# A decoder block on eight cores: own tokens and rotations copied on chip, norm2 as columns, key tiles between c/u parts, the best expert gathered first

### What is the reference?

```python
def reference(x, ...):                       # x: (1, 512, 1024) float32
    xn = rms_norm(x, norm1_g)
    b, c, u, q, k, v, g_conv, g_attn = split(xn @ w_in)       # w_in: 1024 x 8192
    y_conv = (b * causal_dwconv3(c * u)) @ w_out_conv
    y_attn = diff_attention(rope(q), rope(k), v) @ w_out_attn # 8 heads, two maps of 64 each
    h = x + (sigmoid(g_conv) * y_conv + sigmoid(g_attn) * y_attn) @ w_o
    h = h + peer_ffn(rms_norm(h, norm2_g))
    return rms_norm(h, final_norm_g)

def peer_ffn(xn, ...):                       # 8 heads, 16 experts for each token and head
    q = (xn @ w_q).reshape(B, S, 8, 2, 128)
    t1, i1 = top_k(q[..., 0, :] @ keys1.T, 16)     # 128 keys on each side
    t2, i2 = top_k(q[..., 1, :] @ keys2.T, 16)
    top, ix = top_k(all sums of t1 and t2, 16)
    experts = i1[ix // 16] * 128 + i2[ix % 16]
    act = gelu(xn . u_tab[experts]) * softmax(top)
    return sum over experts of act * v_tab[experts]
```

### Which lines change?

`xT_own` (the turned rows of the own 64 tokens and two more) is no longer loaded but copied by GpSimd from `xT_raw`. The cosines and sines of the keys' rotation are loaded once for 32 partitions and copied by GpSimd to the other 96; the sign of the sines comes in as a factor. The gain of norm2 is loaded as columns (`g2`) and applied as `hgT` is written, so `hg` is gone and half of `rows`. Key tile 5 is computed after part 1 of c/u, key tiles 6 and 7 one place earlier, and `k` part 3 is loaded before `c` and `u` part 3. The gated sum is formed on VectorE and turned once. In `route(0)` the first expert is formed straight from the two best keys and gathered before the other 15 are known. The own rows for the dots (`x_dup`) are made from `hgT` with 16 matmuls. The diff is cut to its core; declarations and the host's packing are left out.

```diff
 WO_PARTS = (0, 2, 1, 3)
-LOADS = chunks("k", [0, 1, 2]) + [(n, i) for i in range(CHUNKS) for n in "cu"]
-LOADS += chunks("k", [3]) + chunks("b") + chunks("q") + chunks("gc") + chunks("ga")
+LOADS = chunks("k", [0, 1, 2]) + [(n, i) for i in range(3) for n in "cu"]
+LOADS += chunks("k", [3]) + [("c", 3), ("u", 3)] + chunks("b") + chunks("q") + chunks("gc") + chunks("ga")
 LOADS += chunks("co", [0, 1]) + chunks("v") + chunks("co", [2, 3]) + chunks("ao") + chunks("wo", WO_PARTS)
...
-CONST = {"ident": P, "fold": OWN, "pair": P, "ext": P, "iota": TOPK, "cos": HD // 2, "sin": HD // 2}
-PARAM = {"g1": DC, "conv": DC * KCONV, "subln": P, "lam": 4 * HD, "keys": 2 * NKEY}
+CONST = {"sign": 1, "ident": P, "fold": OWN, "pair": P, "ext": P, "iota": TOPK, "cos": HD // 2, "sin": HD // 2}
+PARAM = {"g1": DC, "g2": DC, "conv": DC * KCONV, "subln": P, "lam": 4 * HD, "keys": 2 * NKEY}
...
         iota_b = sb("iota_b", [P, TOPK], BF16)
-        rows_sb = sb("rows_sb", [P, 2, HALF])
+        rows_sb = sb("rows_sb", [P, HALF])
         h_sb = sb("h_sb", [P, HALF])
...
                 if (name, part) == ("k", 2):
-                    sp.dma_start(rope_sb[:], rope_k).then_inc(rope_in, 16)
-                    sp.dma_start(xT_own[:], x_turned_own).then_inc(x_own_in, 16)
+                    sp.dma_start(rope_sb[0:HD // 2], rope_k).then_inc(rope_in, 16)
                 if (name, part) == ("u", 0):
...
+            for c in range(DC):
+                pool.wait_ge(xT_in[[c in feats for feats in X_PARTS].index(True)], 16)
+                pool.tensor_copy(xT_own[:, c], xT_raw[:, c, 0:EXT]).then_inc(own_turned, 1)
+            pool.wait_ge(own_turned, DC)
+            pool.wait_ge(rope_in, 16)
+            for q in range(1, 4):
+                if q > 1:
+                    pool.wait_ge(rope_spread, q - 1)
+                pool.tensor_copy(rope_sb[q * HD // 2:(q + 1) * HD // 2], rope_sb[0:HD // 2]).then_inc(rope_spread, 1)
...
             for s in range(SLOTS - LAST):
-                if s == 0:
-                    pool.wait_ge(expert_ready, 1)
+                if s <= 1:
+                    pool.wait_ge(expert_ready, s + 1)
                 elif s == TOPK // 2 or s % TOPK == 0:
-                    pool.wait_ge(expert_ready, s // TOPK + 2)
+                    pool.wait_ge(expert_ready, s // TOPK + 3)
                 if UV_SLOTS <= s < GSLOTS:
...
             act.activation(std[:], stat[:], ACT.Sqrt, scale=1.0 / D, bias=eps[:, 0:1]).then_inc(n1_std, 1)
+            split_hi(4)
             rotate(0)
-            split_hi(4)
             rotate(1)
...
             rotate(4)
+            rotate(5)
+            split_hi(6)
+            split_hi(7)
...
                 copy(u_halo[at:at + HALO], bank[at + OWN // 2:at + OWN // 2 + HALO, HALO_BANK]).then_inc(halo_out, 1)
-            rotate(5)
...
                      bank[:, b].rearrange("p (j h t) -> p j h t", j=J, h=2)[:, :, :, src]).then_inc(cuT_out, 1)
-            split_hi(6)
-            split_hi(7)
+            rotate(6)
             act.wait_ge(w_used, sec_done("b"))
             copy(b_sb[:], bank[:, 6]).then_inc(b_out, 1)
-            rotate(6)
             rotate(7)
...
-            act.wait_ge(hg_ready, 2)
-            act.activation(junk_a[:, 0:HALF], bank[:, 2], ACT.Square, accum_out=stat[:, 0:1]).then_inc(h_sq, 1)
-            copy(h_sb[:], bank[:, 2]).then_inc(h_ready, 1)
+            act.wait_ge(h_ready, 2)
+            act.activation(junk_a[:, 0:HALF], h_sb[:], ACT.Square, accum_out=stat[:, 0:1]).then_inc(h_sq, 1)
             act.wait_ge(h_sum, 1)
...
                     dve.wait_ge(xT_hi_done, c + 1)
+                    dve.wait_ge(own_turned, c + 1)
                     v.scalar_tensor_tensor(xT_lo[:, c], xT_raw[:, c], g1[:, c:c + 1], xT_hi[:, c].bitcast(F32),
...
             split_lo(4)
-            dve.wait_ge(x_own_in, 16)
+            dve.wait_ge(own_turned, DC)
             own.after(v.tensor_tensor(xT_own[:], xT_own[:], g1.unsqueeze(2).to_broadcast([P, DC, EXT]), ALU.mult))
...
                 .then_inc(own_ready, 1)
-            dve.wait_ge(rope_in, 16)
-            for k in range(2):
-                v.tensor_tensor(rope_sb[:, k], rope_sb[:, k], bank[:, 7], ALU.mult).then_inc(rope_ready, 1)
+            dve.wait_ge(rope_spread, 3)
+            v.tensor_tensor(rope_sb[:, 0], rope_sb[:, 0], bank[:, 7], ALU.mult).then_inc(rope_ready, 1)
+            v.scalar_tensor_tensor(rope_sb[:, 1], rope_sb[:, 1], sin_sign, bank[:, 7], ALU.mult, ALU.mult)\
+                .then_inc(rope_ready, 1)
...
             rotate(4)
+            rotate(5)
+            split_lo(6)
+            split_lo(7)
...
                 v.tensor_tensor(cu_halo[at], bank[at, HALO_BANK], u_halo[at], ALU.mult).then_inc(halo_ready, 1)
-            rotate(5)
             convolve()
-            split_lo(6)
-            split_lo(7)
             rotate(6)
...
             dve.wait_ge(w_used, sec_done("co"))
-            v.tensor_tensor(mix_b[:], bank[:, 4], sgc[:], ALU.mult).then_inc(mix_b_ready, 1)
+            own.after(v.tensor_tensor(mix_b[:], bank[:, 4], sgc[:], ALU.mult))
             dve.wait_ge(w_used, sec_done("ao"))
             for cols in PIECES:
-                v.tensor_tensor(mix_a[:, cols], bank[:, 5, cols], sga[:, cols], ALU.mult).then_inc(mix_a_ready, 1)
+                own.after(v.tensor_tensor(mix_a[:, cols], bank[:, 5, cols], sga[:, cols], ALU.mult))
+                v.tensor_tensor(mix_a[:, cols], mix_a[:, cols], mix_b[:, cols], ALU.add).then_inc(mix_ready, 1)
...
             for cols in PIECES:
-                v.tensor_tensor(hg[:, cols], bank[:, 2, cols], rows_sb[:, 0, cols], ALU.mult).then_inc(hg_ready, 1)
+                v.tensor_copy(h_sb[:, cols], bank[:, 2, cols]).then_inc(h_ready, 1)
             for k, cols in enumerate(PIECES):
                 dve.wait_ge(hgT_mm, k + 1)
-                v.tensor_copy(hgT[:].rearrange("p j h t -> p (j h t)")[:, cols], bank[:, HGT_BANKS[k], cols])\
+                v.tensor_tensor(hgT[:, 2 * k:2 * k + 2],
+                                bank[:, HGT_BANKS[k], cols].rearrange("p (j h t) -> p j h t", j=2, h=2),
+                                g2[:, 2 * k:2 * k + 2].unsqueeze(3).to_broadcast([P, 2, 2, OWN]), ALU.mult)\
                     .then_inc(hgT_ready, 1)
...
                 done = [own.mark(v.max(tval[:, c, 0:8], src[c])) for c in range(2)]
+                if u == 0:
+                    for c in range(2):
+                        own.wait(done[c])
+                        found = own.mark(v.max_index(tidx[:, c, 0:8], tval[:, c, 0:8], src[c]))
                 for c in range(2):
...
                     done[c] = own.mark(v.max(tval[:, c, 8:16], spare[:, c]))
-                v.max_index(tidx[:, 0, 0:8], tval[:, 0, 0:8], src[0])
+                if u == 0:
+                    own.wait(found)
+                    v.scalar_tensor_tensor(expert[:, 0, 0:1], tidx[:, 0, 0:1], float(NKEY), tidx[:, 1, 0:1],
+                                           ALU.mult, ALU.add).then_inc(expert_ready, 1)
+                else:
+                    v.max_index(tidx[:, 0, 0:8], tval[:, 0, 0:8], src[0])
                 own.wait(done[1])
...
                 v.max_index(tidx[:, 0, 8:16], tval[:, 0, 8:16], spare[:, 0])
-                v.max_index(tidx[:, 1, 0:8], tval[:, 1, 0:8], src[1])
+                if u:
+                    v.max_index(tidx[:, 1, 0:8], tval[:, 1, 0:8], src[1])
                 placed = own.mark(v.max_index(tidx[:, 1, 8:16], tval[:, 1, 8:16], spare[:, 1]))
...
                 if u == 0:
-                    decode(u, 0, 8)
+                    decode(u, 1, 8)
                 own.after(v.match_replace(cand2[:], cval[:, 0:8], sums, LOW))
...
             dve.wait_ge(f_sq, 1)
-            own.after(v.tensor_tensor(o_gain[:], bank[:, 1], rows_sb[:, 1], ALU.mult))
+            own.after(v.tensor_tensor(o_gain[:], bank[:, 1], rows_sb[:], ALU.mult))
             dve.wait_ge(f_std, 1)
...
                 project_halo(part)
-            keys(5)
+                if part == 1:
+                    keys(5)
+            keys(6)
             pe.wait_ge(cu_ready, 1)
...
             project("b", 6, own_x)
-            keys(6)
+            keys(7)
             pe.wait_ge(b_out, 1)
...
             turn(7, b_sb).then_inc(bT_mm, 1)
-            keys(7)
             project("q", 6, own_x)
...
-            def turn_add(src, k, first):
-
-                for j in (2 * k, 2 * k + 1):
-                    last = pe.matmul(turned(MIX_BANKS[k])[:, j], src[:, j * P:(j + 1) * P], ident,
-                                     start=first and j == 2 * k, stop=not first and j == 2 * k + 1)
-                return last
-
-            pe.wait_ge(mix_b_ready, 1)
-            for k in range(2):
-                turn_add(mix_b, k, True)
             project_part("ao", 2, 5, turned_lhs(attnT))
...
             for k in range(2):
-                pe.wait_ge(mix_a_ready, k + 1)
-                turn_add(mix_a, k, False).then_inc(mT_mm, 1)
```

(37 more changed lines are left out.)

### What did one profiled run look like?

One profiled execution on the slowest core, in us unless ns is written; L12 is line 12 of the kernel. 1 busy time (PEld: TensorE's weight loads), 2 busy tenths in 40 slices (PEclk: granted clock), 3 DMA queues, 4 the chain that ended last, 5 costly groups with the idle time before them and its releaser, 6 DMA issues.

```text
span 410.3 us, 3600 instructions; the slowest of 8 cores (404.5 to 410.3 us)
## 1 busy us (share of the span) xinstructions
PE 286.1 (70%) x1298; PEld 130.8 (32%) x1298; DVE 192.2 (47%) x478; ACT 92.4 (23%) x170; POOL 62.4 (15%) x70
## 2 busy tenths in 40 slices
PE   6999979999889999998607190909235642356554
PEld 3776216473226774334304020202001110011111
DVE  2627932724570002025910699996443444434554
ACT  3687803332345112010001303020000000000002
POOL 0000000000000000000772152515133322400000
PEclk9999999999999999988855666666676667866678
DMA  7999999899999999998899999999999999999992
GB/s 207 296 314 337 334 323 331 291 282 329 325 343 323 333 329 338 339 325 279 221 313 327 339 334 325 331 335 335 328 331 324 335 331 330 334 329 335 335 325 81
DMA packets 20178, 128.79 MB, mean 314 GB/s; under 512 B 2368, under 2 KB 2368, under 8 KB 5824
## 3 DMA queue, kind: packets, MB, share of 16 engines
q0 software_dynamic: 9504, 67.11, 49.4%
q1 hardware_dynamic: 9936, 60.39, 45.1%
q10 hardware_dynamic: 720, 1.05, 0.9%
HBM read 128.29 MB, written 0.26 MB: 313 GB/s over the span
## 4 chain that ended last, share of the span: by engine, by line
DMA 44%; PE 28%; DVE 13%; another core or an unknown queue 5%; ACT 4%; issue 4%; SPq 2%; POOL 0%; DVEq 0%; ACTq 0%; POOLq 0%
DMA uv<-in_experts,expert 20%; DMA ring<-in_weights 12%; DMA uv<-in_experts,last_rows 12%; PE bank L962 6%; DVE junk_d L915 4%; PE bank L1218 4%; PE bank L983 4%; PE bank L984 3%; PE bank L985 3%; PE bank L1250 2%; PE bank L1150 2%; ACT k_rot L457 2%; DVE kw_lo L662 1%; SPq L408 1%
## 5 line engine op out<-in xcount | busy, mean ns | idle before, releaser
L1250 PE MATMUL bank<-uv,spread 128*64 128x512 f32 x172 | 60.6, 862 | 68.0 <-DVE spread L926 68.0
L428 POOL DMA_INDIRECT uv<-in_experts,expert x41 | 38.7, 945 | 259.7 <-DVE expert L857 194.4
L915 DVE CUSTOM_DVE_ANT_0 junk_d<-uv,bank 128x1024 bf16<-128x1024 f32 x43 | 52.5, 1221 | 43.6 <-DMA uv<-in_experts,expert 40.8
L1250 PEld LDWEIGHTS bank<-uv,spread 128*64 128x64 f32 x172 | 15.5, 193 | 111.4 <-DVE spread L926 82.7
L962 PE MATMUL bank<-ring,xT_own 128*64 128x512 f32 x192 | 44.5, 600 | 4.5 <-DMA ring<-in_weights 4.5
L1250 PE MATMUL bank<-ring,spread 128*64 128x512 f32 x84 | 28.7, 838 | 20.9 <-DVE spread L926 20.9
L620 ACT ACTIVATE hid<-dots,rs 128x4 f32<-128x4 f32 (+2 forms) x20 | 5.9, 296 | 148.3 <-DVE dots L915 148.3
L915 DVE CUSTOM_DVE_ANT_0 junk_d<-ring,bank 128x1024 bf16<-128x1024 f32 x21 | 25.6, 1220 | 25.6 <-DMA ring<-in_experts,expert 25.1
L428 POOL DMA_INDIRECT ring<-in_experts,expert x21 | 19.7, 940 | 32.0 <-PE bank L1250 20.2
L962 PEld LDWEIGHTS bank<-ring,xT_own 128*64 128x64 f32 x192 | 12.4, 136 | 32.6 <-issue 20.1
L457 ACT ACTIVATE k_rot<-bank 32x512 f32<-32x512 f32 x32 | 18.8, 588 | 15.4 <-PE bank L985 12.5
(11 more groups left out here) (205 smaller groups left out, 397.4 us busy)
## 6 DMA issues: line engine op xcount, KB each, us to landing
ring<-in_weights SPq DMA_DIRECT2D x46, 1024.0 KB, 18.2
late<-in_weights SPq DMA_DIRECT2D x4, 1024.0 KB, 28.8
x_sb<-in_x_tok SPq DMA_DIRECT2D x4, 512.0 KB, 18.5
xT_raw<-in_x_rest SPq DMA_DIRECT2D x3, 512.0 KB, 10.3
ring<-in_k_first ACTq DMA_DIRECT2D x4, 256.0 KB, 9.6
ring<-in_weights SPq DMA_DIRECT2D x2, 512.0 KB, 16.0
uv<-in_experts,expert POOLq DMA_INDIRECT x41, 40.2
xT_raw<-in_x_first SPq DMA_DIRECT2D x2, 256.0 KB, 3.8
```

Source lines behind the costliest of these rows:

```text
L428: pool.indirect_dma_start(out=dst, out_offset=None, in_=table, in_offset=bass.IndirectOffsetOnAxis(ap=rows, axis=0)).then_inc(landed, 16)
L915: v.tensor_tensor_reduce(junk_d[:], uv_slot(s)[:, 0:D], xd, 1.0, 0.0, ALU.mult, ALU.add, accum_out=dots[:, s:s + 1]).then_inc(dot_done, 1)
L1250: last = pe.matmul(bank[half * OWN:(half + 1) * OWN, 1], w, uv_slot(s)[:, D + half * HALF:D + (half + 1) * HALF], start=False, stop=s == S ...
```

### How fast was the old version?

| | |
|---|---|
| time, median of 3 | 409.97 us (409.89 to 410.35) |
| the profiled execution: its own time / span of its slowest core | 412.16 us / 410.3 us |
| spans of the eight cores | 404.5 to 410.3 us (median of cores 0 to 3: 409.5, of 4 to 7: 405.6) |
| TensorE / VectorE / ScalarE / GpSimd busy | 70% / 47% / 23% / 15% |
| moved by DMA | 128.79 MB, mean 314 GB/s |
| of it by indirect DMA (experts) / by plain DMA | 67.11 MB / 60.39 MB and 1.05 MB |
| chain that ended last | DMA 44%, TensorE 28%, VectorE 13% |

### Faster or slower?

The edit saved 1.5% of the run time.

The changed kernel took 403.75 us (median of 4 runs, 403.5 to 404.72) beside 409.93 us (4 runs) for the kernel before: a ratio of 0.9852, 95% interval 0.9834 to 0.9871, or 6.2 us less. In the later runs, in which the kernel before took 406.2 to 406.6 us throughout, it took 401.65 us beside 406.58 us, a ratio of 0.9886 (0.9864 to 0.9907), or 4.9 us less. The two intervals just meet; the gain is some 5 to 6 us. Runs in which one die ran some 5% longer at a lower clock are left out of every figure. They ran in three sets on three chips, each set beside its own runs of the kernel before, so a difference of medians from two sets also holds what differs between the chips.

A forecast was written before the change was run, and what follows sets the result against it. Weight loads were taken to bound the kernel until about 112 us, TensorE from there to the router, gathers filling the DMA engines at the end; 3 + 0.5 + 2 = 5.5 us less gave 404.5 us, between 401.5 and 408.0.

The forecast's parts named there:

- the term for the bytes: Loads until about 112 us: own tokens 0.27 MB and rotations 0.39 MB fewer, at 313 GB/s 2.1 us less.
- The order of the key tiles: DMA dip at 70 to 90 us: the ring waits for late key splits, now ahead of the c/u product; 1 us less.
- The two together: Stretch until about 112 us: fewer bytes and the closed dip give 3 us, within the 4.0 us TensorE allows.
- the way to the other side: GpSimd's three rotation copies hold up key tiles, weights come no earlier, slower second unit starves gathers: 412 us; slower: 0.06.
- The early first expert: Routing: first expert's number ready some 3.3 us earlier; one 1 MB gather fills most of 3.6 us idle, counted 2 us.
- The mix on VectorE: From 112 us to the router: 1.09 us of mix turns leave TensorE, VectorE gets two short additions; net 0.5 us gained.

### Why the time fell as forecast, and the term for the bytes did not hold

**The time.** 404.5 us was forecast, 403.75 us measured. The main cause is that one gather of 1 MB is started before the other experts are known: with that alone undone the kernel took 403.25 us instead of 401.65 us, and the ratio to the kernel before rose from 0.9886 to 0.9936, intervals apart. The mean span of the eight cores over all runs, a finer measure than the slowest core, went from 402.1 us before to 396.8 us, and back to 399.2 us without the early gather: 2.4 of 5.3 us. The order of the key tiles comes next. With it alone undone the mean span was 398.4 us, 1.6 us more; the slowest core lost 1.2 us, which is within the intervals.

**Fewer bytes, forecast at 2.1 us: this step failed.** The forecast took the DMA engines' share of 0.98 from 50 to 112 us for a limit by bytes and divided 0.66 MB by 313 GB/s. With the full loads put back into the changed kernel it took 400.2 us instead of 401.65 us, with overlapping intervals and the same mean span (396.7 and 396.8 us), and with the old order around them fewer bytes gave 402.87 us against 402.3 us. With their late copies the bytes won nothing in either order. The saved time became a hole. SyncE may issue the next chunk only when the split of a key tile has freed a slot. With full loads that came at 46.6 us on the mean core, 5.0 us before the last chunk already issued had landed; in the changed kernel it came at 48.6 us, 1.3 us before. From 40 to 60 us the DMA engines then stood idle for 2.3 us, where with full loads they stood idle for 0.1 us. With the copies made early the hole was 1.1 us and the mean span 396.1 us, 0.6 us under that with full loads: so much of the forecast 2.1 us was had once the copies came early.

**The order of the key tiles, forecast at 1 us for a dip in the DMA share: right in kind, too small.** With full loads it is worth 2.1 us (402.3 us in the old order, 400.2 us in the new), and 1.6 to 1.8 us by the mean spans, with full or reduced loads. The dip is real and came from what the forecast named. In the old order with full loads SyncE waited 14.9 us on core 0 for the split of a late key tile, and the DMA share on the mean core was 0.90 and 0.93 from 70 to 80 and 80 to 90 us; in the new order the wait was 0.3 us and the share 1.00 in both. That is 1.7 us of idle DMA engines. The forecast left out the pauses of TensorE as a second gain: with full loads it was busy 57.6 of the 60 us from 50 to 110 us on the mean core in the old order and 59.7 us in the new, since key tile 5 is there to work on while the chunks of c and u arrive. With the reduced loads the dip from 70 to 90 us was small in the old order (1.00 and 0.98), TensorE still gained 1.25 us, and the order was still worth 1.6 us by the mean span. That speaks for the pauses, but no run separates the two.

**The two together, forecast at 3 us.** In the first measurement the scores ended 2.4 us earlier on the mean core, so the sum came out near by luck: the order gave more than was counted, and the bytes with their late copies nothing.

**The copies on GpSimd, named as the way to the other side.** They did hold up the key tiles: the first rotated tile started at 37.0 us on the mean core, and at 35.4 us with the small load of the rotations moved ahead of a chunk of keys. With that load moved and nothing else changed, the kernel took 400.06 us instead of 401.65 us, every run below every run of the changed kernel; the mean span fell by 0.7 us. So this cost is real, 0.7 us on the mean core and 1.6 us on the slowest; it was outweighed, not absent.

**The early first expert, forecast at 3.3 us sooner and worth 2 us.** The first expert's number came 3.9 us ahead of the next seven, and taking that away alone cost 1.6 us by the medians, 2.0 us by the ratios and 2.4 us by the mean span. The step holds, with its discount. The first gather starts 3.7 us sooner and the next seven 1.2 us sooner, and the last product moved by 2.4 us.

**The mix on VectorE, forecast at a net 0.5 us.** From the last product of the values to the first keys 0.8 us were saved in the traces. With the mix and norm2 put back the kernel took 401.1 us, which is not slower, and the mean span was 397.3 us, 0.5 us more: the forecast size, hardly above the spread. The 16 matmuls for the dots' own rows (1.90 us instead of 1.06 us at the same clock) were undone in the same run, so their price is not known by itself.

**What stays open.** With the whole front of the kernel back as it was, the later parts of the change still took 402.3 us beside 406.27 us, and by the mean span 398.5 us beside 402.3 us, 3.8 us less. The early first expert accounts for 2.4 us of this and the mix with norm2 for 0.5 us; no run tells where the other 0.9 us come from, or whether the two are worth more together. Why the change was worth 6.2 us in the first measurement and 4.9 us in the later one was not tried.

### What carries over to other kernels?

A DMA share near 1 does not say that bytes are the limit: where a ring's slots free late, removed bytes become a hole in the same stretch. Look at what frees the next slot, and how long before the last chunk in flight lands. Cost the pauses of the engine that consumes the chunks too, and give it other work for them. In front of a long stretch that is limited by transfers, start the first transfer from partial knowledge, and expect a part of the lead: here 2.4 of 3.7 us. A copy on chip in place of a load puts an engine's latency behind the load's landing: issue that small load early.

### What did the runs show of the hardware that was not expected?

While GpSimd copied the rotations, some VectorE operations took 1.4 to 6 times as long, and others no longer. In the changed kernel (core 0, timeline):
```profile
32.49 4.47 POOL L438 COPY rope_sb<-rope_sb 32x1024 f32<-32x1024 f32 x3 [16.49 <-DMA rope_sb<-in_rope_k]
32.84 1.77 DVE L669 TENSOR_TENSOR kw_lo<-ring,kw_hi 128x1024 fp32r<-128x1024 f32 x1 [2.90 <-ACT kw_hi L465]
34.53 1.53 DVE L693 TENSOR_TENSOR xT_own<-xT_own,param_sb 128x528 f32<-128x528 f32 x1
...
36.10 0.70 DVE L695 TENSOR_TENSOR xT_own<-xT_own,bank 128x528 f32<-128x528 f32 x1
```
With the load of the rotations issued one chunk earlier (core 0) L669 and L693 run after the copies:
```profile
27.68 3.25 POOL L438 COPY rope_sb<-rope_sb 32x1024 f32<-32x1024 f32 x3 [12.12 <-DMA rope_sb<-in_rope_k]
28.67 0.18 DVE L660 RECIPROCAL rs<-std 128x4 f32<-128x4 f32 x1 [1.57 <-ACT std L514]
28.89 0.94 DVE L661 SCALAR_TENSOR_TENSOR rs_t<-rs 128x4 f32<-128x4 f32 x1
...
32.52 1.23 DVE L669 TENSOR_TENSOR kw_lo<-ring,kw_hi 128x1024 fp32r<-128x1024 f32 x1 [1.58 <-ACT kw_hi L465]
33.66 0.70 DVE L693 TENSOR_TENSOR xT_own<-xT_own,param_sb 128x528 f32<-128x528 f32 x1
```
L693, with two operands in SBUF, took 1.53 us beside the copies and 0.70 us alone, and L669 1.77 and 1.23 us. L695, with one operand in PSUM, took 0.70 us beside them, as it did in the kernel without any copies, and the reciprocal, with one input, 0.18 us in either place. The small L661, whose two inputs are both in SBUF, took 0.94 us beside them and 0.16 us in the changed kernel, where it ran ahead of the copies. GpSimd's copies stretched as well: 3.25 us for the three in one case, 4.47 us in the other.

The Trainium skill, "SBUF — State Buffer", section "Who interferes with whom", states the rule: a VectorE instruction with two SBUF inputs contends with a GpSimd instruction that reads SBUF, and one with at most one SBUF input, outside the two-port modes, does not. The trace agrees, with 1.53 against 0.70 us for the first kind and 0.70 us beside the copies for the second.
